# mLSTM rows spread over the partitions: picking matmuls or DMA from a DRAM scratch, and the order in which a head's squares are added and summed

**Trace summary.** How to read it: one execution, slowest core, us unless ns; L and a number is a source line. 1 busy time by engine, 2 the same in 40 slices (tenths; PEclk the granted TensorE clock), 3 DMA queues, 4 the chain that set the end, 5 groups by cost and what they waited for, 6 DMA issues and landing times. The chain is left out here.

```text
span 2331.4 us, 38437 instructions
## 1 busy us (share of the span) xinstructions
PE 2240.0 (96%) x16046; PEld 1738.9 (75%) x16046; DVE 1168.6 (50%) x1990; ACT 954.0 (41%) x1376; POOL 894.1 (38%) x678
## 2 busy tenths in 40 slices
PE   7999999999999999999999988878999999999997
PEld 5776777787877857777878777776666778888885
DVE  5544833334246457343343777754643757217334
ACT  5423355445253324654353434424266342222243
POOL 4342333334443404334345432223322445545543
PEclk9999999999999999999999999999999999999999
DMA  4221222222322302222233200002211232332332
GB/s 159 83 86 37 73 86 68 73 73 83 99 79 77 100 19 83 90 64 73 73 99 106 82 3 4 4 22 81 66 64 64 80 101 91 100 100 91 99 100 72
DMA packets 50568, 175.18 MB, mean 75 GB/s; under 512 B 6036, under 2 KB 7004, under 8 KB 50396
## 3 DMA queue, kind: packets, MB, share of 16 engines
q1 hardware_dynamic: 50396, 172.73, 22.6%
HBM read 170.60 MB, written 2.11 MB: 74 GB/s over the span
## 5 line engine op out<-in xcount | busy, mean ns | idle before, releaser
L350 POOL TENSOR_TENSOR w_low<-work,w_high 128x512 fp32r<-128x512 f32 x622 | 834.4, 1362 | 1246.5 <-ACT w_high L299 1246.5
L280 PE MATMUL ps<-x_high_tiles,w_high 128*128 128x512 f32 x1544 | 624.4, 404 | 17.7 <-POOL w_low L350 11.0
L299 ACT ACTIVATE w_high<-work 128x1024 fp32r<-128x1024 f32 x311 | 329.2, 1059 | 736.5 <-PE ps L280 732.9
L280 PE MATMUL ps<-x_low_tiles,w_high 128*128 128x512 f32 x1544 | 603.4, 391 | 0.8 <-DVE x_low_tiles L372 0.8
L280 PE MATMUL ps<-x_high_tiles,w_low 128*128 128x512 f32 x1544 | 603.2, 391 | 0.0
L280 PE MATMUL ps<-arena_parts,w_high 128*128 128x512 f32 x1264 | 398.7, 392 | 4.3 <-DVE arena L438 1.6
L280 PEld LDWEIGHTS ps<-x_high_tiles,w_high 128*128 128x128 f32 x1544 | 290.6, 188 | 119.2 <-issue 45.1
L280 PEld LDWEIGHTS ps<-x_low_tiles,w_high 128*128 128x128 f32 x1544 | 290.6, 188 | 64.2 <-DVE x_low_tiles L372 1.6
L280 PEld LDWEIGHTS ps<-x_high_tiles,w_low 128*128 128x128 f32 x1544 | 290.9, 188 | 63.1 <-issue 6.0
L280 PEld LDWEIGHTS ps<-arena_parts,w_high 128*128 128x128 f32 x1264 | 237.9, 188 | 57.2 <-issue 3.2
L280 PE MATMUL ps<-arena_parts,w_low 128*128 128x512 f32 x608 | 237.2, 390 | 0.0
(11 more groups left out here) (444 smaller groups left out, 2834.6 us busy)
## 6 DMA issues: line engine op xcount, KB each, us to landing
work<-w_first SPq DMA_DIRECT2D x178, 512.0 KB, 3.7
work<-w_second SPq DMA_DIRECT2D x134, 512.0 KB, 3.7
xT_sb<-xT SPq DMA_DIRECT2D x8, 256.0 KB, 6.1
outT<-arena SPq DMA_DIRECT2D x8, 256.0 KB, 2.1
arena<-distance_bias SPq DMA_DIRECT2D x4, 256.0 KB
small<-small SPq DMA_DIRECT2D x1, 815.5 KB, 4.5
arena<-consts SPq DMA_DIRECT2D x1, 544.0 KB, 4.1
base<-consts SPq DMA_DIRECT2D x1, 512.0 KB
```

Source lines behind the costliest of these rows:

```text
L280: ins = pe.matmul(out, lhsT, rhs, start=(n == 0 and k == 0 and q == 0), stop=(n == unit["granules"] - 1 and k == len(ops[i]) - 1 and q == 2))
L299: act.activation(m.wh[:, split_of(g), :], m.raw[:, raw_of(g), :], ACT.Copy).then_inc(sem["high_ready"], 1)
L350: pool.tensor_tensor(m.wl[:, split_of(g), part], m.raw[:, raw_of(g), part], m.wh[:, split_of(g), part].bitcast(F32), ALU.subtract).then_in ...
```

**Starting point.**

- median of 3 runs: 2335.91 us (2335.57 to 2339.0)
- the profiled execution, its own time: 2333.18 us
- its span, first to last instruction: 2331.4 us
- TensorE busy: 2240.0 us, 96%
- DVE, ScalarE, GpSimd busy: 50%, 41%, 38%
- mean granted clock of TensorE: 0.994
- DMA: 175.18 MB, 75 GB/s

**Computes.**

```python
bcum = jnp.cumsum(lfj, axis=-1)
dmat = jnp.where(causal, bcum[..., :, None] - bcum[..., None, :] + lij[..., None, :], -jnp.inf)
inter = bcum + m[..., None]
m_row = jnp.maximum(inter, jnp.max(dmat, axis=-1))
w_intra = jnp.exp(dmat - m_row[..., None])
...
s_qk = jnp.einsum('bhld,bhsd->bhls', qj, kj) * w_intra
...
hm = hm * jax.nn.sigmoid(heads(p['ml_o'], ML_HEADS))
y_ml = rmsnorm(hm, ml_norm_g.reshape(ML_HEADS, ML_HD)).reshape(b, s, ML_W) * jax.nn.silu(p['ml_z'])
```

**Change tried.**

- In the tail, the matmuls of `head_rows` go. When the rows G are ready, SP stores all four of them (8 KB) to a DRAM scratch, and a granule later issues four DMAs, each of which reads one row of 2 KB into all 128 partitions of an SBUF tile (256 KB written). DVE waits for its head's DMA and reads SBUF in place of PSUM.
- In the norm, DVE adds a head's two squares (line 1159), and TensorE sums the result with one matmul (line 1130) in place of two. The matmul's turn is 2 * start + 4, the start of granule start + 2. The add is in DVE's turn start + 1.
- The spreading matmuls of rstd go. ScalarE issues the store of the four rows to the scratch (line 1148) and, a turn later, four DMAs as above (line 1152). DVE rescales from SBUF, two turns later than before.
- `gla_side` waits for the total of the sums (`ml_total`), which is the last use of the bank.

```diff
@@ -221,6 +221,10 @@
                     if at == g:
                         sp.wait_ge(sem[name], value)
                         sp.dma_start(dst, extra).then_inc(sem["late"], 16)
+                for at, (name, value), dst, extra, landed in spreads:
+                    if at == g:
+                        sp.wait_ge(sem[name], value)
+                        sp.dma_start(dst, extra).then_inc(sem[landed], 16)
                 sp.dma_start(m.raw[:, raw_of(g), :], src).then_inc(sem[f"raw{raw_of(g)}_loaded"], 16)
                 for dst, src in loads if g == 1 else ():
                     sp.dma_start(dst, src).then_inc(sem["loaded"], 16)
...
@@ -986,11 +990,22 @@
     return Side(["last_own", "den_ready"], tensor, lambda act, sem: iter(()), vector)
 
+def over_partitions(kept, h):
+
+    return bass.AP(tensor=kept.tensor, offset=kept.offset + h * S, ap=[[0, P], [1, S]])
+
+
+def row_spreads(m, kept, at):
+
+    rows = [(at, ("u_ready", 1), kept, m.rows[0:ML_H, 5, :], "ml_rows_kept")]
+    return rows + [(at + 1, ("ml_rows_kept", 16), m.ml_rows[h], over_partitions(kept, h), f"ml_row{h}_spread") for h in range(ML_H)]
+
+
 def mlstm_side(m, after, act_jobs, dve_jobs, flips=0):
 
     q, k, v = m.ml_q, m.ml_k, m.ml_v
     zf, ab, lf, F, u, G = mlstm_rows(m)
-    sbank, rbank = (6, 1, 2), (7, 0)
+    sbank = (6, 1, 2)
 
     steps = [(h, j) for h in range(ML_H) for j in range(T)]
 
...
@@ -1005,12 +1020,6 @@
                                  q[:, 2 * h + kk, j * P:S], start=(kk == 0), stop=(kk == 1))
             last.then_inc(sem["ml_qk_ready"], 1)
 
-        def head_rows(h):
-
-            if h >= 2:
-                pe.wait_ge(sem["ml_arg_ready"], T * (h - 1))
-            pe.matmul(m.ps[:, rbank[h % 2], :], m.pick[0:ML_H, h * P:(h + 1) * P], G, start=True, stop=True).then_inc(sem["ml_rows_ready"], 1)
-
         def sums(h):
             pe.wait_ge(sem["ml_sum_ready"], h + 1)
             pe.matmul(m.ps[0:ML_H, 5, P:S], m.one_column[:, 3 - h:7 - h], m.rs[:, h % 2, 0:S - P], start=False,
...
@@ -1030,8 +1038,6 @@
         for n, (h, j) in enumerate(steps):
             if n + 2 < len(steps):
                 scores(n + 2)
-            if j == 1 and h + 1 < ML_H:
-                head_rows(h + 1)
             pe.wait_ge(sem["ml_w_ready"], n + 1)
             w = m.tmp[:, 2 + n % 2, 0:S - j * P]
             if h and j == 0:
...
@@ -1065,12 +1071,12 @@
         def arguments(n):
             h, j = steps[n]
             if j == 0:
-                dve.wait_ge(sem["ml_rows_ready"], h + 1)
+                dve.wait_ge(sem[f"ml_row{h}_spread"], 16)
 
             a = m.tmp[:, n % 2, 0:S - j * P]
             if n >= 2:
                 dve.wait_ge(sem["ml_w_ready"], n - 1)
-            dve.tensor_scalar(a, m.ps[:, rbank[h % 2], j * P:S], m.u_tok[:, j * ML_H + h:j * ML_H + h + 1], 0.0,
+            dve.tensor_scalar(a, m.ml_rows[h][:, j * P:S], m.u_tok[:, j * ML_H + h:j * ML_H + h + 1], 0.0,
                               ALU.subtract, ALU.max).then_inc(sem["ml_arg_ready"], 1)
 
         dve.wait_ge(sem["gates_dve"], 7)
...
@@ -1106,32 +1112,24 @@
                 else:
                     ins.then_inc(sem["ml_sum_ready"], 1)
 
...
 
-def mlstm_norm(m, bank, start):
+def mlstm_norm(m, bank, start, kept):
 
     gn = m.c1("ml_norm", 8)
     rstd = m.rs[0:ML_H, 2, :]
 
     def tensor(pe, sem):
-        yield from turns(2 * start + 3)
+        yield from turns(2 * start + 4)
         pe.wait_ge(sem["qk_log"], 2 * DSA_H)
         for h in range(ML_H):
-            for e in range(2):
-                pe.wait_ge(sem["ml_sq"], 2 * h + e + 1)
-                ins = pe.matmul(m.ps[0:ML_H, bank, :], m.one_column[:, 3 - h:7 - h], m.ml_squares[:, e, :],
-                                start=(h + e == 0), stop=(h + e == ML_H))
-            ins.then_inc(sem["ml_sum"], 1)
+            pe.wait_ge(sem["ml_sq_added"], h + 1)
+            pe.matmul(m.ps[0:ML_H, bank, :], m.one_column[:, 3 - h:7 - h], m.ml_squares[:, 0, :], start=(h == 0),
+                      stop=(h == ML_H - 1)).then_inc(sem["ml_sum"], 1)
             yield from turns(4)
-        for h in range(ML_H):
-            pe.wait_ge(sem["ml_rstd"], 1)
-            if h:
-                pe.wait_ge(sem["ml_spread_read"], h)
-            pe.matmul(m.ps[:, bank, :], m.pick[0:ML_H, h * P:(h + 1) * P], rstd, start=True, stop=True).then_inc(sem["ml_spread"], 1)
-            yield from turns(2)
 
     def scalar(act, sem):
         yield from turns(start)
...
@@ -1146,24 +1144,35 @@
         act.activation(rstd, rstd, ACT.Ln).then_inc(sem["ml_log"], 1)
         act.wait_ge(sem["ml_log"], 1)
         act.activation(rstd, rstd, ACT.Exp, scale=-0.5).then_inc(sem["ml_rstd"], 1)
+        act.wait_ge(sem["ml_rstd"], 1)
+        act.dma_start(kept, rstd).then_inc(sem["ml_rstd_kept"], 16)
+        yield
+        act.wait_ge(sem["ml_rstd_kept"], 16)
+        for h in range(ML_H):
+            act.dma_start(m.ml_rstds[h], over_partitions(kept, h)).then_inc(sem[f"ml_rstd{h}_spread"], 16)
 
     def vector(dve, sem):
-        yield from turns(start + 2 * ML_H)
+        yield from turns(start)
+        for h in range(ML_H):
+            yield
+            dve.wait_ge(sem["ml_sq"], 2 * h + 2)
+            dve.tensor_tensor(m.ml_squares[:, 0, :], m.ml_squares[:, 0, :], m.ml_squares[:, 1, :], ALU.add).then_inc(sem["ml_sq_added"], 1)
+            yield
         dve.wait_ge(sem["den_ready"], 1)
         dve.wait_ge(sem["ml_sum"], ML_H)
         dve.scalar_tensor_tensor(out=rstd, in0=m.ps[0:ML_H, bank, :], scalar=1.0 / 256, in1=rstd, op0=ALU.mult,
                                  op1=ALU.add).then_inc(sem["ml_total"], 1)
-        yield from turns(2)
+        yield from turns(4)
         for h in range(ML_H):
-            dve.wait_ge(sem["ml_spread"], h + 1)
+            dve.wait_ge(sem[f"ml_rstd{h}_spread"], 16)
             for e in range(2):
                 x, g = m.yT[:, 2 * h + e, :], gn[:, 2 * h + e:2 * h + e + 1]
-                ins = dve.scalar_tensor_tensor(out=x, in0=x, scalar=g, in1=m.ps[:, bank, :], op0=ALU.mult, op1=ALU.mult)
+                ins = dve.scalar_tensor_tensor(out=x, in0=x, scalar=g, in1=m.ml_rstds[h], op0=ALU.mult, op1=ALU.mult)
             ins.then_inc(sem["ml_spread_read"], 1)
             yield
         dve.wait_ge(sem["ml_spread_read"], ML_H)
 
...
 
 def gla_side(m, banks, qkv_jobs, act_jobs):
...
@@ -1179,7 +1188,7 @@
     def tensor(pe, sem):
 
         pe.wait_ge(sem["o_taken"], DSA_H)
-        pe.wait_ge(sem["ml_spread_read"], ML_H)
+        pe.wait_ge(sem["ml_total"], 1)
         for i in range(2):
             ins = pe.matmul(AB[i], m.c1("w_a", 256)[32:64, i * P:(i + 1) * P], m.gate_rows, start=True, stop=True)
         ins.then_inc(sem["gla_z_ready"], 1)
...
+        spread = sb("spread", [P, 2, S])
...
+        m.ml_rows = [spread[:, 0, :], spread[:, 1, :], rs[:, 2, :], arena[:, 28, :]]
+        m.ml_rstds = [spread[:, 0, :], spread[:, 1, :], arena[:, 28, :], arena[:, 29, :]]
...
             product_stage(nc, m, second_weights(layer) + weights_after, both + after, banks=4, begun=begun, late=late, ahead=ahead,
+                          spreads=row_spreads(m, row_scratch[2 * layer + 2], granules(both + after) + len(ahead) - 2) if ahead else (),
...
-                                        mlstm_norm(m, 7, start=DSA_AT + 6),
+                                        mlstm_norm(m, 7, start=DSA_AT + 6, kept=row_scratch[2 * layer + 1]),
...
-                      late=[(3, ("low_ready", 2), *load) for load in bias_in] + bounce)
+                      late=[(3, ("low_ready", 2), *load) for load in bias_in] + bounce, spreads=row_spreads(m, row_scratch[0], granules(units)))
...
+    rows = nc.dram_tensor("spread_rows", (2 * DEPTH, ML_H, S), F32, kind="Internal").ap()
```

More of the change, by code:

```diff
@@ L145, in later, with product_stage @@
     return Side(side.names, shift(side.tensor, 2 * granules), shift(side.scalar, granules), shift(side.vector, granules))
-def product_stage(nc, m, weights, units, splits=(), all_first=False, side=None, banks=NB, norm=None, begun=None, begun_split=NSPLIT, ahead=(), late=(), held=(), stores=(), scaled=None, arrive=(), arrivals=None, constants=()):
+def product_stage(nc, m, weights, units, splits=(), all_first=False, side=None, banks=NB, norm=None, begun=None, begun_split=NSPLIT, ahead=(), late=(), held=(), stores=(), scaled=None, arrive=(), arrivals=None, constants=(), spreads=()):
     jobs, done_at, unit_of = [], [], []
@@ L1021, in tensor @@
         pe.wait_ge(sem["relu_ready"], (T - 1) * IDX_H)
-        head_rows(0)
         pe.wait_ge(sem["gates_act"], 18)
@@ L1107, in vector @@
                     ins.then_inc(sem["ml_sum_ready"], 1)
-    return Side(["ml_rows_ready", "ml_qk_ready", "ml_arg_ready", "ml_exp_ready", "ml_w_ready", "ml_num_done", "ml_sum_ready", "ml_sum_used",
+    return Side(["ml_rows_kept", *[f"ml_row{h}_spread" for h in range(ML_H)], "ml_qk_ready", "ml_arg_ready", "ml_exp_ready", "ml_w_ready", "ml_num_done", "ml_sum_ready", "ml_sum_used",
```

(9 more changed lines are left out.)

**Outcome.** New time over old: 1.0075, so slower.

The changed kernel takes 2354.68 us (median of 4 runs, 2354.0 to 2356.67), the kernel before 2337.45 (4 runs, 2335.57 to 2339.9): **ratio 1.0075, 95% interval 1.0063 to 1.0087**, so 17.2 us slower. The forecast was +20.9 us.

The account below looks back on a forecast made before the run. TensorE was taken to bound both places. Waits of 34.4 us plus 9.6 of clock less 23.1 of removed matmuls gave +20.9 us, 2356.8 us against the median, with an 8-in-10 range of 2344 to 2367.

Parts of the forecast that it names:

- two tails: Tail, line 1012: removing four picking matmuls in each tail saves 4.15 us a tail, both 8.3 us.
- spreading matmuls of rstd: Norm, line 1133: removing eight matmuls at a pitch of 1.05 us saves 8.4 us.
- second matmul of a pair: Norm, line 1125: one matmul instead of two saves 0.8 us in each of eight places, 6.4 us.
- waits for the add: Norm: TensorE's single squares matmul waits for DVE's add in three heads a layer, 17.2 us a layer, both 34.4 us.
- clock: Behind the norm's six waits TensorE's clock falls to half, 1.6 us each, adding 9.6 us.
- sum: Whole kernel: 34.4 + 9.6 - 23.1 = +20.9 us, 0.9% slower.
- The bound: Norm and tail: TensorE bounds both, so a removed instruction saves its whole pitch and a wait costs its whole length.
- the small gain of the first matmul: Tail, picking matmul ahead of the loop: takes 1.05 us, but removal gains only 0.4, as the first weights come late.
- the exception of the fourth head: Norm, fourth head: no evacuation on DVE in this granule, add done by 415.8 before TensorE arrives at 416.17; no wait.
- the stated ends of 0 and 2.5: Clock loss behind each wait in the norm: 0 to 2.5 us around 1.6, since falls or returns may come late.
- The work beside: DMAs, DVE adds and later rescaling beside other work: nothing, up to +3 us at the high end, -1 if earlier bank helps.
- The one on the faster side: Norm: DVE runs the add ahead of the evacuation, no wait, only removals stay, 2312.8 us; chance 5%.

Follow-up runs that it names:

- e3: Changed kernel without DVE's add, TensorE's pair of matmuls as in the kernel before at 2 * start + 3, DMAs kept: 2318.1 us, ratio 0.9919 to the kernel before.
- e2: Changed kernel with DVE's add one turn earlier, TensorE's sum where it was: 2310.68 us, ratio 0.9887 to the kernel before.
- e5: Changed kernel with zero-weight matmuls keeping TensorE busy in the first three waits of each layer: 2339.15 us, ratio 1.0026 to the kernel before.
- e4: Kernel before with only DVE's add and the single sum at 2 * start + 4, rows still spread by picking matmuls: 2377.03 us, ratio 1.017.
- e8: The kernel before once more, unchanged: ratio 0.9998 to the kernel before.
- e6: Changed kernel with the add in its turn but ahead of the attention step, behind the evacuation: 2324.73 us, ratio 0.9966 to the kernel before.

**Why the prediction was right, and which terms were off.**

| term, both layers | forecast | measured |
|---|---|---|
| two tails | -8.3 | -8.26 (before to after) |
| spreading matmuls of rstd | -8.4 | -9.85 (before to e3) |
| second matmul of a pair | -6.4 | -6.62 (e3 to e2) |
| waits for the add | +34.4 | +33.06 (six gaps) |
| clock | +9.6 | +11.57 (after less e2 less the gaps) |
| sum | +20.9 | +19.9 |

The errors partly cancel: the clock was put 2.0 us too low, the waits 1.3 too high, and the two removals in the norm 1.7 too low. So the sum is closer than its terms.

- **The bound.** Both places are bound by TensorE, as read from the earlier trace rows: removals are worth their pitch to within 0.2 us a matmul, and waits cost their length, which e5 shows to 0.12 us of 16.53.
- **The tails.** The step from the earlier trace rows and the small gain of the first matmul from the earlier trace rows were both right; 4.15 forecast, 4.14 and 4.12 measured. The next matmul was taken at 202.5, and came at 203.50 in a trace that runs 1.03 us late by then: 202.47.
- **The spreading matmuls** were mis-sized: 9.85 us where 8.4 was put down. The pitch of 1.05 is right, but the matmul ahead of each one was slower for it, and this was not counted. The fourth head's place in the first layer, in the kernel before and then in e3, where the products follow the attention matmuls (x4) directly:

```profile
451.08 0.60 PE L1490 MATMUL ps<-base,rs 128*128 128x128 f32 x4
451.61 1.12 PE L1133 MATMUL ps<-rs,base 4*128 4x512 f32 x2
452.66 0.50 PE L280 MATMUL ps<-w_high,x_high_tiles 128*128 128x512 f32 x1
453.00 0.39 PE L280 MATMUL ps<-w_low,x_high_tiles 128*128 128x512 f32 x1
```

```profile
444.21 0.60 PE L1496 MATMUL ps<-base,rs 128*128 128x128 f32 x4
444.57 0.48 PE L284 MATMUL ps<-w_high,x_high_tiles 128*128 128x512 f32 x1
444.88 0.40 PE L284 MATMUL ps<-w_low,x_high_tiles 128*128 128x512 f32 x1
```

The four attention matmuls take 0.53 us up to the picking matmul and 0.36 without it, and the first product behind 0.34 against 0.31. That is 0.2 us on top of the pitch; in the other seven places it is the same to 0.02. Eight times 0.2 is 1.6 us, which covers the missing 1.45.

- **The waits.** The mechanism, the places, the releaser and the exception of the fourth head are as forecast: 5.9, 5.4, 5.9, 0 against 5.78, 5.06, 5.69, 0. In the second head the add took 1.11 us where 1.28 was put in from the earlier trace rows, and 0.68 in all others. Only there had a GpSimd instruction (the split of weights, line 354) begun before the add: it had 0.56 us left.
- **The clock.** It fell behind all six waits, though they are 2 us shorter than that of the earlier trace rows. 1.6 us each was forecast from the earlier trace rows; with the time of e2 and the gaps taken off, it is 1.8 and 2.1 a wait in the first trace (stages 2 and 3) and 2.5 and 2.2 in the second: inside the stated ends of 0 and 2.5, near the upper one. What varies is how much of the time at 0.50 lies behind the waits and not within them: 11.1 and 12.7 us in the first trace, 15.6 and 13.4 in the second, and half of each is the loss to within 0.4 us. The Trainium skill's rule in "TensorE: Matmul & The Clock Gate", section "HAM oscillation — how this bites in real kernels", that an array left idle between bursts starts the next one at half clock, agrees with these traces: 0.50 behind each of the six waits.
- **The work beside.** Nothing was put down for the DMAs, and nothing is there: stage 1, in which SP issues its five, is 186.69 to 186.78 us with and without them. ScalarE's lie within what e3 measures: the spreading matmuls with their neighbours make eight times 1.25 = 10.0 us, and the stages of e3 gained 9.85, so at most 0.2 us is left for these DMAs and the tail's second five. The rows land later than the 1.7 us of the earlier trace rows that were taken for them: 3.1 to 5.2 us on SP's queue, 3.1 to 6.9 on ScalarE's in this trace. In one tail DVE's first argument did wait for its DMA (14.3 us of idle DVE end with it), but TensorE was still at its products, so this cost nothing.
- **The rivals.** The one on the faster side said that an add ahead of the evacuation gives 2312.8 us. It is not what this kernel does, but e2 is that kernel: 2310.68.

What is open: by the medians the changed kernel is 17.2 and 18.1 us slower, by the stages of their two traces 19.9 and 22.3. All kernels with the DMAs come out 1 to 5 us under the sum of their stages, e4 and e8, which have none, 0.6 and 1.4. It lies in the last part or ahead of the first product, both noisy, and no run tells whether it is chance. The profiled execution of the kernel before (2333.18 us) ran 4.3 us under its median, that of the changed kernel at its median, so part of the difference lies in executions that left no trace.

Not tried: issuing each DMA twice over, which would price one directly.

**What to carry to other kernels.**

On an engine that is never idle, a cheaper instruction that waits for another engine is dear. Ask what that engine must finish first: here the add of 0.7 us stood behind an attention step and an evacuation that TensorE's own last matmul had released, and each wait of 5.5 us cost another 2 in clock. The remedy is one turn earlier for the producer or one granule later for the consumer; either turned +0.75% into -1.1%. Picking matmuls that only spread a row can go to DMAs if the row is ready a granule ahead, and each is worth its pitch plus what it costs its neighbours, here 1.05 and 0.2 us.

**What was not expected of the hardware.**

- A gap of 2.0 us was followed by a fall of the clock in five of six places (e6; behind one of 1.70 us, at a change of stage of the kernel before, it stayed at 1.00). Such a fall costs almost as much as one of 5.7: 8.4 us of clock for 12.1 us of gaps, against 11.6 for 33.1. The reason is where it falls: in e6 all of the time at 0.50 lies behind the gap, under matmuls, and in the long waits part of it lies in the wait. Filling a wait with useless matmuls is then a gain of its own: e5 is 0.5% faster than the changed kernel.
- With the same gaps to 0.01 us, the clock's part of a stage varied from 5.4 to 7.5 us between two executions, as the clock fell earlier or later in the waits.
- A DMA that spreads a 2 KB row over 128 partitions landed after 3.1 to 6.9 us in the trace of the changed kernel, and after 8.6 once in that of e2.
